# Banded first dilated group: 128 queries by 256 keys, joined with the residue groups by partition block

## The chip, the cores and the metric

The kernel runs on all eight NeuronCores of one Trainium2 chip, two dies of four cores. Each core computes 128 of the 512 tokens of one of two sequences and exchanges nothing with the others. The time is that of the slowest core, in device microseconds; lower is better.

## The reference

Two layers over a sequence of 512 tokens, 1024 wide, in float32. Layer A has eight heads of dilated attention and four of memory attention; layer B is gated linear attention. Only the dilated attention is changed. It has three groups with dilations 1, 4 and 16. Each group has its own queries, keys and values, and all three are combined by the softmax of their log sums, which equals one softmax over all keys of the three groups:

```python
DIL_GROUPS = ((128, 1), (512, 4), (2048, 16))
s = jnp.where(valid, s + bias, NEG)        # |delta| <= C, C = window // (2 * dil) = 64
m = jnp.max(s, axis=-1, keepdims=True)
p = jnp.exp(s - m)
l = jnp.sum(p, axis=-1, keepdims=True)
o = (p / l) @ v ;  lse = m + jnp.log(l)
o = sum(softmax(lses)[g] * outs[g])        # over the three groups
```

A query of group 0 sees the keys at most 64 tokens away. A query of group 1 sees keys of its own residue modulo 4, at most 64 steps of 4 away; one of group 2, those of its residue modulo 16.

## The kernel before

**Order of work.** `program_steps()` writes one list of steps by hand. Every engine walks this list in the same order and does its share of each step; semaphores join the engines. TensorE counts a finished step in `step_done` (`after`), and whoever empties a bank counts it in `free` (`moved`); TensorE waits for `free` before it writes a bank again. Since each engine runs its own instructions strictly in program order, an instruction that waits holds all that stand behind it.

**Weights.** A float32 product is made of three fp32r matmuls of split operands (`three`, L381 to L383). Weights arrive by DMA in a ring `w_raw` of 6144 columns. ScalarE writes the high part (`w_hi`, L935), VectorE the low part (`w_lo`, L1240), into a ring of 5120 columns, in parts of 512 or 768. `parts_by_step` fixes at which step each part is made, up to 3072 columns ahead of its use.

**Units.** Queries and keys of one head and one group are one unit of seven products (A11, SUM21, DIFF, CROSS, FALL, A12, A22), which need sums of weight quarters. GpSimd makes four sums a unit (L640); they are placed in the raw ring over parts of the unit before, and so wait until that unit's last `w_lo` is made. The products use three banks in turn: A11, DIFF, FALL and A22 the same one, SUM21 and CROSS a second, A12 the third. ScalarE empties A11, SUM21, DIFF and A22 (L976), VectorE adds CROSS, FALL and A12 to what is there (L1256). After the three units of a head from head 1 on, GpSimd halves the bias table for the next head (L656).

**A head before.** Tokens lie by residue modulo 4. A head has four value tiles of 128 tokens and 384 columns (`v`, three groups together), then 21 products. In between stand the four score tiles, transposes and the value product of the head before. A score tile (`S`, L763 to L771) multiplies 128 queries of one residue with all 512 keys of group 0 (fp32r, three matmuls) and with the 128 keys of its residue in groups 1 and 2 (plain float32). VectorE adds the bias and takes the minima of the negated scores (L1457, L1459), ScalarE the exp with its sum (L944), VectorE scales (L1319, L1321). Each row holds all keys of its query, so each tile is finished by itself. Six transposes (L776) and eight fp32 matmuls of 512 columns and sixteen of 128 (each of the four and eight matmuls gives two records) make the value product (L781, L785). The high and low parts of group 0's query and key (L1037, L1416) are made at the first value tile of the next head.

## Time and profile before

| | us |
|---|---|
| three timed runs | 960.49, 961.62, 964.95; median 961.62 |
| profiled execution, first to last instruction on its slowest core (core 3) | 960.4 |
| cores of die 0 / die 1 in it, medians | 957.6 / 945.1 |
| TensorE busy | 885.9 (92%) |
| VectorE, ScalarE, GpSimd busy | 592.4, 470.2, 254.5 |

The page gives the span of the profiled execution and no separate time around it. The dilated heads fill about 141 to 692 us of the span: head 0 with the memory attention in between until about 220 us, then seven heads of equal length.

### The profile page before, as it was taken

The numbers are of one execution on the slowest core, as the hardware profiler recorded it, in microseconds if no ns is written. First come the engines' busy times: TensorE is split into PE (matmuls) and PEld (weight loads), VectorE is DVE, ScalarE is ACT, GpSimd is POOL, SyncE is SP. The second block draws the span as 40 slices with busy tenths as digits, with TensorE's granted clock in tenths as the row PEclk, the third lists the DMA queues.
The fourth block names the chain that finished last, engine by engine and source line by source line (L and its number), as shares of the span: only waits on it lengthen the run. The fifth ranks groups of instructions, "written<-read, shape, count | busy, mean of one in ns | idle before, by whom it ended". The sixth has DMA issues, their size and how long they took to land.

```text
span 960.4 us, 14175 instructions; the slowest of 8 cores (938.9 to 960.4 us)
## 1 busy us (share of the span) xinstructions
PE 885.9 (92%) x5394; PEld 793.7 (83%) x5394; DVE 592.4 (62%) x1029; ACT 470.2 (49%) x926; POOL 254.5 (26%) x151
## 2 busy tenths in 40 slices
PE   2779999999999999999999999999899989999985
PEld 0569988989899889898999989998688866888764
DVE  2977633654766566656665676667764555466965
ACT  3655434544535436344454454544743445436664
POOL 1534120410642534517325264263000100000000
PEclk9787888889999999999999999999999999999988
DMA  9122431121131131221322123121732541224562
GB/s 270 45 88 88 130 112 67 56 77 67 56 121 45 34 143 56 88 77 35 121 76 79 45 78 125 41 88 40 246 111 88 170 169 66 66 88 154 187 195 100
DMA packets 22123, 95.72 MB, mean 100 GB/s; under 512 B 2532, under 2 KB 2548, under 8 KB 21672
## 3 DMA queue, kind: packets, MB, share of 16 engines
q1 hardware_dynamic: 20304, 87.04, 26.8%
q0 software_dynamic: 1664, 7.49, 2.4%
q8 instruction: 44, 0.72, 0.3%
q10 hardware_dynamic: 88, 0.28, 0.1%
q14 instruction: 23, 0.19, 0.1%
HBM read 94.28 MB, written 0.52 MB: 99 GB/s over the span
## 4 chain that ended last, share of the span: by engine, by line
PE 69%; DVE 15%; ACT 6%; issue 5%; DMA 4%; POOL 1%; ACTq 0%; SPq 0%; DVEq 0%; POOLq 0%
PE bank L381 20%; PE bank L383 19%; PE bank L382 19%; DVE w_lo L1240 6%; PE bank L781 3%; DMA w_raw<-in_weights 3%; ACT w_hi L935 2%; PE bank L776 2%; PE bank L785 1%; POOL w_raw L640 1%; DMA b_wg<-in_wg 1%; PE bank L770 1%; PE bank L809 1%; PE bank L797 1%; DVE y L1300 1%
## 5 line engine op out<-in xcount | busy, mean ns | idle before, releaser
L1240 DVE TENSOR_TENSOR w_lo<-w_raw,w_hi 128x512 fp32r<-128x512 f32 (+1 forms) x396 | 342.6, 894 | 166.9 <-ACT w_hi L935 165.1
L640 POOL TENSOR_TENSOR w_raw<-w_raw 128x512 f32<-128x512 f32 x120 | 189.8, 1592 | 379.9 <-DVE w_lo L1240 251.0
L935 ACT ACTIVATE w_hi<-w_raw 128x512 fp32r<-128x512 f32 (+1 forms) x396 | 239.3, 642 | 86.6 <-POOL w_raw L640 58.8
L381 PE MATMUL bank<-t_hi,w_hi 128*128 128x256 f32 x480 | 142.1, 296 | 11.3 <-DVE qk L1256 7.2
L381 PE MATMUL bank<-w_hi,h_hi 128*128 128x384 f32 (+1 forms) x392 | 146.5, 374 | 6.3 <-DVE w_lo L1240 3.4
L382 PE MATMUL bank<-w_lo,h_hi 128*128 128x384 f32 (+1 forms) x392 | 141.4, 361 | 0.0
L383 PE MATMUL bank<-w_hi,h_lo 128*128 128x384 f32 (+1 forms) x392 | 141.3, 361 | 0.0
L383 PE MATMUL bank<-t_hi,w_lo 128*128 128x256 f32 x480 | 138.6, 289 | 0.0
L382 PE MATMUL bank<-t_lo,w_hi 128*128 128x256 f32 x480 | 138.5, 289 | 0.0
L381 PE MATMUL bank<-h_hi,w_hi 128*128 128x256 f32 (+1 forms) x400 | 123.7, 309 | 15.4 <-DVE h_lo L1305 8.4
L382 PE MATMUL bank<-h_lo,w_hi 128*128 128x256 f32 (+1 forms) x400 | 120.9, 302 | 0.0
L383 PE MATMUL bank<-h_hi,w_lo 128*128 128x256 f32 (+1 forms) x400 | 120.8, 302 | 0.0
L381 PEld LDWEIGHTS bank<-t_hi,w_hi 128*128 128x128 f32 x480 | 95.4, 199 | 14.3 <-DVE qk L1256 9.0
L381 PEld LDWEIGHTS bank<-h_hi,w_hi 128*128 128x128 f32 x400 | 80.2, 200 | 20.1 <-DVE h_lo L1305 10.2
L382 PEld LDWEIGHTS bank<-t_lo,w_hi 128*128 128x128 f32 x480 | 95.5, 199 | 0.1
L383 PEld LDWEIGHTS bank<-t_hi,w_lo 128*128 128x128 f32 x480 | 95.5, 199 | 0.0
L381 PEld LDWEIGHTS bank<-w_hi,h_hi 128*128 128x128 f32 x392 | 75.8, 193 | 14.8 <-issue 7.3
L382 PEld LDWEIGHTS bank<-h_lo,w_hi 128*128 128x128 f32 x400 | 80.3, 201 | 1.8
L383 PEld LDWEIGHTS bank<-h_hi,w_lo 128*128 128x128 f32 x400 | 80.0, 200 | 2.0
L382 PEld LDWEIGHTS bank<-w_lo,h_hi 128*128 128x128 f32 x392 | 76.1, 194 | 5.5 <-issue 0.3
L383 PEld LDWEIGHTS bank<-w_hi,h_lo 128*128 128x128 f32 x392 | 75.8, 193 | 5.8
L976 ACT ACTIVATE qk<-bank 128x256 f32<-128x256 f32 x96 | 36.7, 383 | 85.9 <-PE bank L383 85.9
(281 smaller groups left out, 1299.4 us busy)
## 6 DMA issues: line engine op xcount, KB each, us to landing
w_raw<-in_weights SPq DMA_DIRECT2D x83, 512.0 KB, 4.6
w_raw<-in_weights SPq DMA_DIRECT2D x52, 768.0 KB, 4.8
y<-in_xT SPq DMA_DIRECT2D x4, 512.0 KB, 9.3
y<-in_mT POOLq DMA_DIRECT2D x2, 1024.0 KB, 8.9
x<-in_xN POOLq DMA_DIRECT2D x4, 512.0 KB, 7.9
bias<-in_bias POOLq DMA_DIRECT2D x1, 1152.0 KB, 18.3
b_later<-in_later POOLq DMA_DIRECT2D x1, 576.0 KB, 4.6
b_masks<-in_masks POOLq DMA_DIRECT2D x1, 512.0 KB, 5.8
```

What stands on the lines that cost most here:

```text
L381: pe.matmul(out, a[0], b[0], start=first, stop=False, skip_group_check=True)
L382: pe.matmul(out, a[0], b[1], start=False, stop=False, skip_group_check=True)
L383: return pe.matmul(out, a[1], b[0], start=False, stop=last, skip_group_check=True)
L640: pool.tensor_tensor(out, a, b, op).then_inc(sum_done, 1)
L770: mm = pe.matmul(bank[3][:, (g - 1) * P:g * P], qk[:, 2 * g, q], qk[:, 2 * g + 1, q], start=(g == 1), stop=(g == 2), skip_group_check=True)
L776: mm = pe.transpose(bank[4 + c // 4][:, c % 4 * P:(c % 4 + 1) * P], p[r % 2][:, c * P:(c + 1) * P], ident[:])
L781: pe.matmul(z[:], v[hd % 2][:, r, 0:HD], pT0[:, r, :], start=(r == 0), stop=False, skip_group_check=True)
L785: mm = pe.matmul(z[:, q], v[hd % 2][:, r, g * HD:(g + 1) * HD], pT12[:, g - 1, q], start=False, stop=(r == NT - 1 and g == 2), skip_group_ ...
L797: mm = pe.matmul(z[:, t * NMEM:(t + 1) * NMEM], qm[:, hd, tok:tok + P], kmT[:, hd, :], start=(t == 0), stop=(t == 1), skip_group_check=True)
L935: act.activation(w_hi[:, PART_PLACE[k]:PART_PLACE[k] + PART_SIZE[k]], raw_part(k), ACT.Copy).then_inc(hi_done, 1)
L976: act.activation(out, bank[b][:, 0:width], func, **kw).then_inc(free[b], 1)
L1240: dve.tensor_tensor(w_lo[:, c], raw_part(k), w_hi[:, c].bitcast(F32), ALU.subtract).then_inc(lo_done, 1)
```

## The change

- Group 0 is taken in tiles of 128 consecutive tokens as queries and the 256 consecutive tokens around them as keys: the fp32r score matmuls have 256 columns, not 512. The tokens lie in natural order; the last tile wraps around.
- Groups 1 and 2 stay in tiles by residue. So the two halves of one row of a score tile belong to different queries. The 128 partitions are four blocks of 32, and tile u of group 0 and tile u of the residues are laid out so that the other half of any query is in the same partition of another tile. ScalarE takes the exp of each half by its own minimum; after the fourth tile VectorE and ScalarE join the halves (`join_lows`, an exp of the gaps, `join_sums`), and VectorE scales eight halves of 256 columns.
- ScalarE copies queries to this layout: group 0 while splitting it, groups 1 and 2 in four copies each (`moves_queries`). Keys of a residue are read from natural order with a step of four, and the value product of groups 1 and 2 writes the bank with a step of four.
- Values are made for two heads at a time: `v0` of 256 columns by consecutive tokens, `v12` of 512 columns by residue, both in the odd heads only. Even heads from 2 on have no value tiles.
- The split of query and key moves to the third product of the second unit of the same head, on ScalarE and on VectorE.
- Head 0 alternates its 21 products with 20 steps of memory attention. A score tile has one bank, not two, and alternates over two of them.
- The bias table has 2048 columns, not 2304. The input by tokens (`xN`) falls away; the residual is read from `xT`, and its add (L1490) has no steps.

Left out below are the access patterns of the layout (`strided`, `crossed`, `same_token`, `block_of`, `tile_home`), buffers, and the copies from the transposes' banks, which are two to four a tile where there were two.

```diff
-    for h in range(DIL_HEADS):
-        products = [p for g in range(NG) for p in unit("qk", h, g)]
-        cuts = [0, 4, 8, 12, 15, 18, 21]
-        pieces = [[("v", h, t)] for t in range(NT)] + [products[a:b] for a, b in zip(cuts, cuts[1:])]
-        for u, piece in enumerate(pieces):
-            if h == 0:
-                if u >= 4 and u % 2 == 0:
-                    steps.append(("MPV", (u - 4) // 2))
-                if 2 <= u <= 9:
-                    steps.append(("MT", u - 2))
-                if 1 <= u <= 8:
-                    steps.append(("MS", u - 1))
-            else:
-                steps += [("MPV", MEM_HEADS - 1)] if (h, u) == (1, 0) else []
-                steps += {1: [("S", h - 1, 0)], 2: [("S", h - 1, 1)], 3: [("S", h - 1, 2), ("T", h - 1, 0)],
-                          4: [("S", h - 1, 3), ("T", h - 1, 1)], 5: [("T", h - 1, 2)], 6: [("T", h - 1, 3)],
-                          7: [("PV", h - 1)]}.get(u, [])
-            steps += piece
+    memory = [("MS", 0), ("MS", 1)]
+    for i in range(2 * MEM_HEADS):
+        memory += [("MT", i)] + ([("MS", i + 2)] if i + 2 < 2 * MEM_HEADS else []) + ([("MPV", i // 2)] if i % 2 else [])
+    products = [p for g in range(NG) for p in unit("qk", 0, g)]
+    for i, p in enumerate(products):
+        steps += memory[i:i + 1] + [p]
+    for h in range(1, DIL_HEADS):
+        a, b, c = (unit("qk", h, g) for g in range(NG))
+        if h % 2:
+            m, e = h // 2, h - 1
+            keys, residues = [("v0", m, w) for w in range(NT)], [("v12", m, r) for r in range(NT)]
+            steps += [keys[0]]
+            for u in range(NT):
+                steps += [("S", e, u)] + keys[u + 1:u + 2]
+            steps += residues[:2] + [("T", e, 0)] + residues[2:3] + [("T", e, 1), ("T", e, 2)] + residues[3:] + [("T", e, 3)]
+            steps += a[:2] + [("PV", e)] + a[2:] + b + c
+        else:
+            o = h - 1
+            steps += a[:1] + [("S", o, 0)] + a[1:3] + [("S", o, 1)] + a[3:5] + [("S", o, 2)] + a[5:] + [("S", o, 3)]
+            steps += b[:5] + [("T", o, 0)] + b[5:] + [("T", o, 1)] + c[:1] + [("T", o, 2)] + c[1:3] + [("T", o, 3)]
+            steps += c[3:5] + [("PV", o)] + c[5:]
     h = DIL_HEADS - 1
     late = unit("gate", 2) + unit("gate", 3)
-    steps += late[:2] + [("S", h, 0)] + late[2:5] + [("S", h, 1), ("T", h, 0)] + late[5:8] + [("S", h, 2), ("T", h, 1)] + late[8:11]
-    steps += [("S", h, 3), ("T", h, 2)] + late[11:] + [("T", h, 3), ("PV", h)]
+    steps += late[:2] + [("S", h, 0)] + late[2:3] + [("S", h, 1)] + late[3:4] + [("S", h, 2)] + late[4:5] + [("S", h, 3)] + late[5:9]
+    steps += [("T", h, 0)] + late[9:10] + [("T", h, 1)] + late[10:11] + [("T", h, 2)] + late[11:] + [("T", h, 3), ("PV", h)]
...
+        groups, parts = ((0,), (range(0, 4), range(4, 8))) if kind == "v0" else ((1, 2), GROUPS3)
+        return "a_win", parts[key[2]], [((3 * g + 2) * DIL_W + (2 * key[1] + i) * HD, HD) for i in range(2) for g in groups]
...
-    if step[0] == "v" and step[1] > 0 and step[2] == 0:
-        return step[1] - 1
-    return DIL_HEADS - 1 if step == ("gate", LATE, A11) else None
-
-
-def later_exp(step):
-
-    return step[2] == NT - 1 and step[1] < DIL_HEADS - 1
+    return step[1] if step[0] == "qk" and step[2:] == (1, DIFF) else None
+
+
+def moves_queries(step):
+
+    if step[0] == "qk" and step[2:] == (2, SUM21):
+        return "qk", step[1], 1
+    before = STEPS[AT[step] - 1]
+    return before[:3] if before[0] == "qk" and before[2:] == (2, A22) else None
+
+
+def joins(step, ahead):
+
+    n = AT[step] - ahead
+    return STEPS[n][1] if n >= 0 and STEPS[n][0] == "S" and STEPS[n][2] == NT - 1 else None
...
+    if kind in ("S", "T"):
+        return [(2 if kind == "S" else 4) + step[2] % 2]
...
+        def tile_tokens(a, u):
+
+            turns = [(2, 2), (1, 2)]
+            if u < NT - 1:
+                return strided(a, P // 2 + u * P, *turns, (RES, QW))
+            return strided(a, SEQ - P // 2, *turns, (P // 2 - SEQ, 2), (RES, QW // 2))
...
+                elif kind in VALUES:
+                    at = step[2]
+                    tokens = slice(at * P, (at + 1) * P) if kind == "v0" else slice(at, at + RES * (P - 1) + 1, RES)
                     for key in slots_of(step):
                         for k, w in zip(slot_source(key)[1], weights(key)):
-                            mm = three(pe, z[:, 0:VW], [a[:, k, tok:tok + P] for a in h], w, k == 0, k == KC - 1)
+                            mm = three(pe, z[:, 0:slot_width(key)], [a[:, k, tokens] for a in h], w, k == 0, k == KC - 1)
                 elif kind == "S":
-                    _, hd, r = step
-                    if r == 0:
+                    _, hd, u = step
+                    if u == 0:
 
                         for j in (CROSS, A12, A22):
                             moved(pe, ("qk", hd, NG - 1, j))
                         pe.wait_ge(qkl_done, hd + 1)
-                    q = slice(r * P, (r + 1) * P)
-                    three(pe, bank[2][:], [a[:, 0, q] for a in (qk_hi, qk_lo)], [a[:, 1, :] for a in (qk_hi, qk_lo)], True, True)
+                        pe.wait_ge(q12_done, 2 * (hd + 1))
+                    three(pe, z[:, 0:2 * P], [a[:, u * P:(u + 1) * P] for a in (q_hi, q_lo)],
+                          [a[:, u * P:(u + 2) * P] for a in (k_hi, k_lo)], True, False)
                     for g in (1, 2):
-                        mm = pe.matmul(bank[3][:, (g - 1) * P:g * P], qk[:, 2 * g, q], qk[:, 2 * g + 1, q], start=(g == 1),
-                                       stop=(g == 2), skip_group_check=True)
+                        mm = pe.matmul(z[:, (g + 1) * P:(g + 2) * P], q12[:, g - 1, u * P:(u + 1) * P], k12[:, g - 1, u:SEQ:RES],
+                                       start=False, stop=(g == 2), skip_group_check=True)
                 elif kind == "T":
-                    _, hd, r = step
-                    pe.wait_ge(p_ready, NT * hd + r + 1)
-                    for c in range(6):
-                        mm = pe.transpose(bank[4 + c // 4][:, c % 4 * P:(c % 4 + 1) * P], p[r % 2][:, c * P:(c + 1) * P], ident[:])
+                    _, hd, u = step
+                    pe.wait_ge(p_ready, NT * hd + u + 1)
+                    for i, c in enumerate([1, 0, 2, 3] if u == NT - 1 else range(NT)):
+                        mm = pe.transpose(z[:, i * P:(i + 1) * P], p[:, u, c * P:(c + 1) * P], ident[:])
                 elif kind == "PV":
                     hd = step[1]
+                    moved(pe, ("T", hd, NT - 2))
                     moved(pe, ("T", hd, NT - 1))
-                    for r in range(NT):
-                        pe.matmul(z[:], v[hd % 2][:, r, 0:HD], pT0[:, r, :], start=(r == 0), stop=False, skip_group_check=True)
+                    e = hd % 2
+                    for w in range(NT):
+                        out = strided(z[:], 0, ((NT - 1) * P, 2), (1, P)) if w == 0 else z[:, (w - 1) * P:(w + 1) * P]
+                        pe.matmul(out, v0[:, w, e * HD:(e + 1) * HD], pT0[:, w * 2 * P:(w + 1) * 2 * P], start=(w == 0), stop=False,
+                                  skip_group_check=True)
                     for r in range(NT):
                         for g in (1, 2):
-                            q = slice(r * P, (r + 1) * P)
-                            mm = pe.matmul(z[:, q], v[hd % 2][:, r, g * HD:(g + 1) * HD], pT12[:, g - 1, q], start=False,
+                            at = (2 * e + g - 1) * HD
+                            mm = pe.matmul(z[:, r:SEQ:RES], v12[:, r, at:at + HD], pT12[:, g - 1, r * P:(r + 1) * P], start=False,
...
+            def exp_scores(hd, u):
+                act.wait_ge(neg_done, NT * hd + u + 1)
+                moved(act, ("S", hd, u))
+                for g in range(2):
+                    c = p[:, u, g * 2 * P:(g + 1) * 2 * P]
+                    e = act.activation(c, c, ACT.Exp, scale=-1.0, bias=low_s[:, g, u:u + 1], accum_out=sum_s[:, g, u:u + 1])
+                e.then_inc(exp_done, 1)
...
-                    act.activation(qk_hi[:], qk[:, 0:2, :], ACT.Copy).then_inc(qkh_done, 1)
+                    for u in range(NT):
+                        act.activation(tile_home(q_hi[:], u, u * P, 0), tile_tokens(query_rows(0), u), ACT.Copy)
+                    act.activation(k_hi[:, 0:SEQ], qk[:, 1, :], ACT.Copy)
+                    act.activation(k_hi[:, SEQ:], qk[:, 1, 0:P], ACT.Copy).then_inc(qkh_done, 1)
+                if moves_queries(step) is not None:
+                    _, hd, g = moves_queries(step)
+                    for j in (CROSS, FALL, A12, A22):
+                        moved(act, ("qk", hd, g, j))
+                    for u in range(NT):
+                        x = act.activation(tile_home(q12[:, g - 1, :], u, 0, P), tile_tokens(query_rows(g), u), ACT.Copy)
+                    x.then_inc(q12_done, 1)
+                if n > 0 and STEPS[n - 1][0] == "S":
+                    exp_scores(*STEPS[n - 1][1:])
+                if joins(step, 2) is not None:
+                    act.wait_ge(gap_done, joins(step, 2) + 1)
+                    act.activation(part_s, part_s, ACT.Exp).then_inc(weigh_done, 1)
...
-            def scale_probs(hd, r):
-                dve.wait_ge(exp_done, NT * hd + r + 1)
-                own.add(dve.reciprocal(rl[:, r % 2, 0:1], l[:, r % 2, 0:1]))
+            def join_lows(hd):
+
+                dve.wait_ge(exp_done, NT * (hd + 1))
+                for b in range(NT):
+                    own.add(dve.tensor_tensor(block_of(best_s, b), block_of(low_s, b), same_token(low_s, b), ALU.min))
                 own.wait()
-                dve.tensor_scalar(p[r % 2][:], p[r % 2][:], rl[:, r % 2, 0:1], None, ALU.mult).then_inc(p_ready, 1)
+                dve.tensor_tensor(part_s, best_s, low_s, ALU.subtract).then_inc(gap_done, 1)
+
+            def join_sums(hd):
+
+                dve.wait_ge(weigh_done, hd + 1)
+                own.add(dve.tensor_tensor(sum_s, sum_s, part_s, ALU.mult))
+                own.wait()
+                for b in range(NT):
+                    own.add(dve.tensor_tensor(block_of(all_s, b), block_of(sum_s, b), same_token(sum_s, b), ALU.add))
+                own.wait()
+                own.add(dve.reciprocal(all_s, all_s))
+                own.wait()
+                own.add(dve.tensor_tensor(factor_s, all_s, part_s, ALU.mult))
+                own.wait()
+                for u in range(NT):
+                    for g in range(2):
+                        c = p[:, u, g * 2 * P:(g + 1) * 2 * P]
+                        x = dve.tensor_scalar(c, c, factor_s[:, g, u:u + 1], None, ALU.mult)
+                    x.then_inc(p_ready, 1)
...
-                    dve.tensor_tensor(qk_lo[:], qk[:, 0:2, :], qk_hi[:].bitcast(F32), ALU.subtract).then_inc(qkl_done, 1)
+                    for u in range(NT):
+                        dve.tensor_tensor(tile_home(q_lo[:], u, u * P, 0), tile_tokens(query_rows(0), u),
+                                          tile_home(q_hi[:], u, u * P, 0).bitcast(F32), ALU.subtract)
+                    dve.tensor_tensor(k_lo[:, 0:SEQ], qk[:, 1, :], k_hi[:, 0:SEQ].bitcast(F32), ALU.subtract)
+                    dve.tensor_tensor(k_lo[:, SEQ:], qk[:, 1, 0:P], k_hi[:, SEQ:].bitcast(F32), ALU.subtract).then_inc(qkl_done, 1)
+                if joins(step, 1) is not None:
+                    join_lows(joins(step, 1))
...
-                    dve.tensor_tensor_reduce(p[i][:, 0:SEQ], bank[2][:], bias[:, r * SEQ:(r + 1) * SEQ], -SCALE, 3e38, ALU.add, ALU.min,
-                                             mx[:, i, 0:1]).then_inc(free[2], 1)
-                    dve.tensor_tensor_reduce(p[i][:, SEQ:], bank[3][:, 0:2 * P], bias[:, NT * SEQ:], -SCALE, 3e38, ALU.add, ALU.min,
-                                             mx[:, i, 1:2]).then_inc(free[3], 1)
-                    moved(dve, step)
-                    dve.tensor_tensor(nm[:, i, 0:1], mx[:, i, 0:1], mx[:, i, 1:2], ALU.min).then_inc(neg_done, 1)
+                    carrier(u)
+                    for g in range(2):
+                        c = slice(g * 2 * P, (g + 1) * 2 * P)
+                        x = dve.tensor_tensor_reduce(p[:, u, c], bank[bs[0]][:, c], bias[:, u * SEQ + g * 2 * P:u * SEQ + (g + 1) * 2 * P],
+                                                     -SCALE, 3e38, ALU.add, ALU.min, low_s[:, g, u:u + 1])
+                        x.then_inc((neg_done, free[bs[0]])[g], 1)
...
-                if n > 0 and STEPS[n - 1][0] == "S" and not later_exp(STEPS[n - 1]):
-                    scale_probs(*STEPS[n - 1][1:])
+                if joins(step, 2) is not None:
+                    join_sums(joins(step, 2))
```

## Rows read from the trace of the kernel before

**Rows 1.** page, section 4: shares of the chain that ended last
```profile
PE 69%; DVE 15%; ACT 6%; issue 5%; DMA 4%; POOL 1%; ACTq 0%; SPq 0%; DVEq 0%; POOLq 0%
```

**Rows 2.** core 3 by stretch: PE, PEld, DVE, ACT, POOL busy; clock; DMA
```profile
58.00:64.00 6.00, 5.72 (x19) 4.67 (x20) 3.48 (x7) 2.12 (x3) 0.00 (x0) 0.74 0.60 149
...
240.00:660.00 420.00, 404.52 (x2891) 382.61 (x2888) 271.04 (x458) 198.92 (x398) 186.88 (x94) 1.00 0.22 77
```

**Rows 3.** TensorE in order of time: start, us, instruction, [idle before <-releaser]
```profile
58.28 0.77 PE L381 MATMUL bank<-h_hi,w_hi 128*128 128x512 f32 x1 [4.54 <-DVE w_lo L1240]
...
250.57 0.39 PE L381 MATMUL bank<-t_hi,w_hi 128*128 128x256 f32 x1 [0.97 <-DVE qk L1256]
...
623.44 0.39 PE L381 MATMUL bank<-t_hi,w_hi 128*128 128x256 f32 x1 [0.95 <-DVE qk L1256]
```

**Rows 4.** TensorE in order of time, 235 to 246 us
```profile
235.78 0.33 PE L381 MATMUL bank<-w_hi,h_hi 128*128 128x384 f32 x1
...
238.38 0.39 PE L381 MATMUL bank<-qk_hi 128*128 128x512 f32 x1
...
239.07 0.61 PE L770 MATMUL bank<-qk 128*128 128x128 f32 x4
239.52 0.82 PE L776 MATMUL bank<-ident,p 128*128 128x128 f32 x6
240.09 0.36 PE L381 MATMUL bank<-h_hi,w_hi 128*128 128x256 f32 x1
...
240.53 0.28 PE L381 MATMUL bank<-h_hi,w_hi 128*128 128x256 f32 x1
...
245.80 0.28 PE L383 MATMUL bank<-h_hi,w_lo 128*128 128x256 f32 x1
```

**Rows 5.** TensorE in order of time, the value product of head 0
```profile
259.96 3.60 PE L781 MATMUL bank<-pT,v 128*128 128x512 f32 x8
263.40 1.95 PE L785 MATMUL bank<-pT,v 128*128 128x128 f32 x16
265.10 0.36 PE L381 MATMUL bank<-h_hi,w_hi 128*128 128x256 f32 x1
```

**Rows 6.** GpSimd in order of time
```profile
307.00 6.79 POOL L640 TENSOR_TENSOR w_raw<-w_raw 128x512 f32<-128x512 f32 x4 [19.79 <-DVE w_lo L1240]
...
324.51 6.47 POOL L656 TENSOR_SCALAR bias<-bias 128x2304 f32<-128x2304 f32 x1
...
386.94 6.47 POOL L656 TENSOR_SCALAR bias<-bias 128x2304 f32<-128x2304 f32 x1
```

**Rows 7.** VectorE in order of time
```profile
307.48 3.48 DVE L1240 TENSOR_TENSOR w_lo<-w_raw,w_hi 128x512 fp32r<-128x512 f32 x2
...
319.32 0.69 DVE L1240 TENSOR_TENSOR w_lo<-w_raw,w_hi 128x512 fp32r<-128x512 f32 x1 [1.47 <-ACT w_hi L935]
...
323.67 1.42 DVE L1240 TENSOR_TENSOR w_lo<-w_raw,w_hi 128x512 fp32r<-128x512 f32 x1
...
329.62 1.45 DVE L1240 TENSOR_TENSOR w_lo<-w_raw,w_hi 128x512 fp32r<-128x512 f32 x1
...
392.12 1.38 DVE L1240 TENSOR_TENSOR w_lo<-w_raw,w_hi 128x512 fp32r<-128x512 f32 x1
```

**Rows 8.** VectorE by line and shape: count, busy us, mean ns, idle
```profile
L1240 DVE TENSOR_TENSOR w_lo<-w_raw,w_hi 128x512 fp32r<-128x512 f32 x364 | 309.7, 882 | 133.6 <-ACT w_hi L935 132.0
...
L1416 DVE TENSOR_TENSOR qk_lo<-qk,qk_hi 128x1024 fp32r<-128x1024 f32 x8 | 16.0, 2000 | 1.4 <-ACT qk_hi L1037 1.4
...
L1462 DVE TENSOR_TENSOR small<-small 128x1 f32<-128x1 f32 x32 | 6.2, 193 | 3.7 <-DVE small L1459 0.5
...
L1569 DVE TENSOR_SCALAR b_memP<-b_memP,small 128x256 f32<-128x256 f32 x4 | 1.1, 350 | 0.0
```

**Rows 9.** groups of ScalarE's instructions by line and shape
```profile
L1037 ACT ACTIVATE qk_hi<-qk 128x1024 fp32r<-128x1024 f32 x8 | 8.4, 1048 | 0.0
L1101 ACT ACTIVATE p<-bank,small 128x256 f32<-128x256 f32 x16 | 7.4, 470 | 11.4 <-DVE small L1468 11.4
```

192 lines of the change are left out of this document (103 added, 89 removed).

## The prediction

> **What bounds the kernel now.** I read the chain of waits first: 69% of it is matmuls, 15% VectorE, so TensorE sets the end [rows 1]. Then busy time by stage: in 240 to 660 us, where heads 1 to 7 run, TensorE is busy 404.5 of 420 us at full clock, VectorE 271, ScalarE 199, GpSimd 187 [rows 2]. Only 15.5 us of that stage are TensorE's waits, so a gain must come from fewer matmul columns. A head lasts (623.44 - 250.57) / 6 = 62.1 us; each holds a wait of about 0.96 us for a product's add on VectorE (`qk` L1256), which frees a bank [rows 3].
>
> Bars of matmuls overlap, so I take costs from start to start. An fp32r matmul of 256 columns takes 0.12 us (44 of them from 240.53 to 245.80), of 384 0.173 (15 from 235.78 to 238.38), of 512 0.23. A score tile is 0.69 us for its three wide matmuls and 0.45 for four records of plain fp32; its six transposes 0.57 [rows 4]. A head's value product takes 3.44 us for the eight records of 512 columns, 1.70 for the sixteen of 128 [rows 5].
>
> **What the change takes from TensorE.**
> - Scores: three matmuls of 256 columns, not 512: 0.69 - 0.36 = 0.33 us a tile. Transposes: four for six, 0.19 us. 0.52 x 32 tiles = 16.6 us.
> - Value product: eight records go from 512 to 256 columns: 1.72 us x 8 heads = 13.8 us.
> - Values: 32 tiles x 24 x 0.173 = 133 us become 16 x 24 x (0.12 + 0.23) = 134: +1 us.
>
> Sum: 29 us less on the engine that sets the end. VectorE and ScalarE get fewer score columns but more small operations; both stay well under the stage's length. What decides is where those stand in their queues.
>
> **What it puts in VectorE's queue.** TensorE uses three banks in turn for a unit's seven products. The seventh (A22) needs the bank of the fifth (FALL), which VectorE's add frees. Products are 12 x 0.12 = 1.43 us apart, so A22 is due 8.6 us after the unit's start. The add's small margin shows in today's 0.96 us. Two blocks now stand before it in the second unit (group 1) of a head: in every head the split of query and key (six subtractions, moved there from the value phase), and in the even heads 2, 4 and 6, which have no value phase, also the join (minima, sums, factors, eight scalings).
>
> The price of these hangs on GpSimd. A `w_lo` takes 0.69 us alone. While GpSimd sums weights it takes 1.4, and two in succession took 3.48: each waited for a whole sum [rows 6, 7]. The bias operation tells more. It runs 6.47 us; a `w_lo` that starts at 329.62 ends at 331.07, 0.09 us after the bias operation, and one that starts at 392.12 at 393.50, again 0.09 after it [rows 6, 7]; all seven bias operations of the trace look like this. At half speed the end would not follow the other engine's. So I read an exclusive turn: an operation of VectorE with two inputs in SBUF waits until GpSimd's running instruction is done, and the two engines alternate. Adds from a bank are not held (0.4 us each, whatever GpSimd does).
> The Trainium skill, "SBUF — State Buffer", "SBUF: two separate sides", calls the shared port pair "an exclusive lock, not a bandwidth split"; the two rows agree, and by the other reading, half speed, the time would be that of rival 1.
>
> Today the bias operation starts after the third unit's sums, as TensorE enters the 5.1 us value product, and VectorE has nothing to do but wait; it costs one `w_lo`. The change moves the value product away from there and puts split and join in front of it. GpSimd sums for the third unit from some 3.3 us into the second one (after the `w_lo` of A22; four sums take 6.79 us [rows 6]), so the bias operation begins at about 10 us and holds 6.47 x 8/9 = 5.75 us, for fewer columns.
>
> - Odd heads, from the second unit's start. ScalarE's high parts: two products 2.9, evacuation and one `w_hi` 1.0, six copies of 1024 columns together 1.6 (1.05 as one [rows 9]): VectorE can split at 5.5. Its lock users up to FALL's add are six subtractions and two `w_lo`, eight, against three sums and the bias operation. With alternation the bias comes in between. Split pieces and sums to about 10, one `w_lo` and an add to 11, bias to 16, the second `w_lo` and FALL's add to 16.8: a wait of 16.8 - 8.6 = 8.2 us. If every piece got by before the bias: 5.5 + 1.9 (the split, by its 2.00 us mean for 1024 columns [rows 8]) + 2 x 0.7 + 0.7 = 9.5, a wait of 0.9. I take 6.5, nearer the rows on the lock. x 4 = 26 us.
> - Even heads. VectorE: last minimum and exps 2.3 (an exp 0.47 [rows 9]), minima 0.8 (a small one 0.19 [rows 8]), four `w_lo` 2.8, sums and factors 1.6, eight scalings 2.2 (0.35 each, some 0.27 from start to start [rows 8]), split 1.9, two adds 0.7: 12.3 us with GpSimd idle, against a due time of 9.4 (8.6 and the first transposes): a wait of 2.9. With GpSimd's sums and bias interleaved, 10 us more less what lies in gaps: 20 to 21, a wait of 11 to 12. I take 9.5. x 3 = 28.5 us.
> - Clock. After 4.54 us idle the stretch 58 to 64 us ran at a granted 0.74, a mix of the 1.2 and 2.4 GHz levels: 6 x 0.26 = 1.6 us [rows 2, 3]. Seven such waits; not all reach that length: 1.0 each, 7 us.
> - Score tiles of the same three heads wait for the last queries' four copies, with one product as cover: 1.0 us each (0 to 1.5), 3 us.
> - Head 0: memory tiles stand closer together; VectorE waits there for two exps of 0.47 in each of eight. 0 to 7.5, I take 2. Head 7's transposes follow the join closely: 0 to 5, I take 1.5.
> - Joins of heads 0, 2, 4, 6 run under 33 us of values, where VectorE and GpSimd are both light: nothing. Without this cover each would cost what an even head does.
>
> Waits after: 26 + 28.5 + 7 + 3 + 3.5 = 68 us, in place of 15.5.
>
> **The sum.** -29 + (68 - 15.5) = +23.5 us. The profiled span is 960.4 us, the median of the timed runs 961.6, 1.2 above it. 960.4 + 23.5 + 1.2 = **985 us**.
>
> **Strides.** No matmul of before reads or writes with a step. Now the sixteen residue records of a value product write every fourth column of the bank, the residue keys are read with a step of four, and v12's stationary tiles too. Between nothing (plain fp32 already takes 1.70 / 16 = 0.11 us for 128 columns, twice the fp32r time a column, which may leave room) and double: 1.70 x 8 = 13.6 us, for the keys 0.45 x 32 = 14.4. A stationary load twice as slow still fits under a 0.23 us matmul. I take nothing, by the slow records.
> The Trainium skill, "PSUM — Partial Sum Buffer", Specifications (TRN2), gives PSUM 8-byte lines and says that any non-contiguous pattern slows matmuls significantly; by it the sum would be the 999 us of rival 3. No run here shows it yet.
>
> **Rivals.**
> 1. The other side, faster: VectorE is slowed but not shut out, and its pieces slip between GpSimd's instructions. Waits of 3 x 5 in even heads and 4 x 2 in odd, 1.5 for the clock, 8 small: 32.5. -29 + 32.5 - 15.5 = -12: **950 us**. It decides below 44.5 us of waits in all. For it: small pieces need little of a gap, and `w_lo` has a mean of 0.88 us, nearer 0.69 than 1.8 [rows 8]. Against: the ends at the bias operation's.
> 2. Half gives back what was won, waits of 40 to 49 us: **961 us**, no change to be told.
> 3. Strided output at double time on top of the forecast: 985 + 13.6 = **999 us**. For it: the page's rule. Against: the plain-fp32 records' pace.
> 4. Waits hardly longer than today, 15 us, as no queue comes late: -29, **932 us**. Against: the 0.96 us that a much shorter queue costs today.
>
> That the matmuls don't get shorter is hardly a rival: 256 columns at 0.12 us stand in the trace by the hundred.
>
> **Chances.** Forecast 0.40 (its own range 970 to 1000), rival 1 0.28, rival 2 0.14, rival 3 0.12, rival 4 0.06. Half a percent is about what a measurement can tell from no change. Faster by more: rivals 1 (but 0.01) and 4, 0.33; within: rival 2 and 0.01, 0.15; slower: 0.52. Range: from the fast rival with some room, 938, to the slow one with some, 1003.
>
> **What would show it.** In the changed profile score matmuls 0.12 us apart, four transposes in 0.38 us, a value product of 1.72 + 1.70; 3.4 for its sixteen records is rival 3. TensorE's longest waits should be on VectorE's product add late in a head's second unit, 6 to 8 us in heads 1, 3, 5, 7 and some 10 in 2, 4, 6, with the bias operation beside them and a subtraction of VectorE that ends just behind it. Waits of 2 and 5 us in the same places are rival 1. If they stand on `w_lo` instead, or before the scores, my step on the queue is wrong. TensorE's busy time should fall by about 29 us; a smaller fall means the columns were not on it. A time under 966 us makes the forecast wrong.

## The result and the profile after

The changed kernel takes 1018.11 us (median of four runs, 1016.65 to 1020.12) against 963.29 us for the kernel before, measured beside it (median of 960.49, 961.62, 964.95 and 989.89): a ratio of 1.0572, 95% interval 1.0552 to 1.0592. The forecast was 985, at most 1003. The sign was right and the size was not: 55 us slower where 23.5 were forecast. In some executions of any kernel a few of the eight cores are granted a lower clock and take longer, so the ratios leave these out as far as they can be told, and where a range or a pair of times is given below it is of the fastest executions.

The page after, busy time and shares of the chain, beside [rows 1]:

```profile
PE 886.2 (87%) x5330; PEld 808.7 (80%) x5330; DVE 606.7 (60%) x1157; ACT 497.1 (49%) x1142; POOL 232.3 (23%) x151
...
PE 61%; DVE 20%; ACT 9%; issue 6%; DMA 4%; POOL 0%; ACTq 0%; SPq 0%; DVEq 0%; POOLq 0%
```

TensorE's share of the chain fell from 69 to 61%, VectorE's rose from 15 to 20. TensorE's busy time did not fall by 29 us, as the prediction wanted for a sign that the columns were on it: it is 886.2 us where it was 885.9. The balance below shows why: the columns went, and slower matmuls took their place. TensorE's waits in order of time, one pair of heads (start, us of the instruction, [idle before <-releaser]), beside [rows 3]:

```profile
264.73 0.58 PE L406 MATMUL bank<-t_hi,w_hi 128*128 128x256 f32 x1 [6.15 <-DVE k L1339]
...
311.51 1.08 PE L826 MATMUL bank<-ident,p 128*128 128x128 f32 x4 [7.22 <-DVE p L1423]
316.85 0.58 PE L406 MATMUL bank<-t_hi,w_hi 128*128 128x256 f32 x1 [1.70 <-DVE k L1339]
```

The first is the A22 of an odd head's second unit, forecast at 6.5 us. The other two, 8.9 us together, are the even head's, forecast at 9.5. The larger of them stands at the head's first transposes, which wait for the join's scaling (L1423), and only 1.70 us stand at the product add, where the prediction had all of it. These waits come again in each pair of heads. A pair, from one value product to that two heads on, now takes 140.0 to 140.7 us on core 3, where it took 124 to 125. VectorE and GpSimd beside these waits (start, us, instruction):

```profile
255.16 3.41 DVE L1520 TENSOR_TENSOR q_lo<-qk,q_hi 128x128 fp32r<-128x128 f32 x4 [0.77 <-ACT k_hi L1107]
258.49 4.11 DVE L1522 TENSOR_TENSOR k_lo<-qk,k_hi 128x512 fp32r<-128x512 f32 x1
...
303.04 6.21 DVE L1414 TENSOR_TENSOR small<-small 32x8 f32<-32x8 f32 x4
...
309.72 1.38 DVE L1423 TENSOR_SCALAR p<-p,small 128x256 f32<-128x256 f32 x1
```

```profile
258.38 5.40 POOL L705 TENSOR_SCALAR bias<-bias 128x2048 f32<-128x2048 f32 x1
...
305.60 5.36 POOL L705 TENSOR_SCALAR bias<-bias 128x2048 f32<-128x2048 f32 x1
```

A subtraction of 512 columns, 0.67 us where nothing is beside it (e1 below), takes 4.11; it was issued 0.11 us into GpSimd's bias operation. Of the four additions of eight columns two, of 1.2 us each, stand beside weight sums of GpSimd, and the last, 3.57 us, beside the bias operation. The scaling behind them, one input in SBUF and 0.3 to 0.4 us elsewhere, takes 1.38 and ends 0.14 us behind the bias operation's end.

What the forecast missed is in the granted clock of the same core (window: length, busy us of PE, PEld, DVE, ACT, POOL, then clock, DMA share and GB/s):

```profile
258.50:264.70 6.20, 0.08 (x1) 0.00 (x0) 6.20 (x8) 0.57 (x1) 5.29 (x1) 0.82 0.00 0
264.70:269.20 4.50, 4.47 (x21) 4.47 (x22) 2.08 (x4) 0.90 (x2) 0.00 (x0) 0.50 0.47 147
311.40:316.80 5.40, 3.65 (x16) 3.38 (x16) 5.40 (x17) 1.37 (x3) 0.00 (x0) 0.50 0.00 0
316.80:320.30 3.50, 3.45 (x17) 3.45 (x17) 1.53 (x3) 0.48 (x2) 0.00 (x0) 0.50 0.00 0
```

After each long wait TensorE runs at 0.50, the 1.2 GHz level: here for 4.5 us in the odd head and for 8.9 us, with a further wait inside, in the even one (3.6 and 8.4 at the least in the other heads). Matmuls of 256 columns stand 0.213 us apart there, not 0.12.

**The balance.** I added TensorE's starts, start to next start, by kind of step, from the same product of the memory queries (101.89 us before, 101.37 after) to the start of head 7's value product (685.23, 734.45), core 3 in both, us:

| | before | after | change |
|---|---|---|---|
| score matmuls fp32r / transposes / value products' eight records | 23.3 / 22.8 / 24.1 | 11.7 / 17.9 / 12.1 | -28.5 |
| values | 141.8 | 141.4 | -0.4 |
| memory steps (keys, values, scores, outputs) | 40.1 | 35.9 | -4.2 |
| value products' sixteen records | 11.9 | 11.9 | 0 |
| residue scores (four records a tile) | 13.0 | 22.8 | +9.8 |
| products of 256 columns | 285.5 | 306.4 | +21.0 |
| waits | 20.9 | 72.8 | +51.9 |
| sum | 583.3 | 633.1 | +49.8 |

From head 7's value product to the end it is 5.3 us more (275.2 and 280.5). The eight records of head 7's own value product lie there too; they fell from 5.2 to 1.8 us, so the rest of the end took 8.7 us more. The memory steps got shorter because core 3 ran at a mean clock of 0.80 from 80 to 220 us in the profile before; that is not of the change. The products took less on core 5 of the same execution, which had a clock of 0.990: 280.8 us. Against it, matmuls over 0.18 us apart carry 20 of the 25.6 us added, nearly all at half clock; the other 6 stand just ahead of and just behind waits (36 waits behind a product where there were 15), where the last matmul drains and the next one starts anew.

### The profile page after: what moved, and what is told of

It reads as the page before. It is cut to its first block, busy times and chain, and to the rows that moved or that the text cites. A ratio compares the mean times of both kernels' runs of the same rounds, so it can differ in the third digit from the quotient of the medians.

```text
span 1014.9 us, 14434 instructions; the slowest of 8 cores (1006.0 to 1014.9 us)
## 1 busy us (share of the span) xinstructions
PE 886.2 (87%) x5330; PEld 808.7 (80%) x5330; DVE 606.7 (60%) x1157; ACT 497.1 (49%) x1142; POOL 232.3 (23%) x151
## 4 chain that ended last, share of the span: by engine, by line
PE 61%; DVE 20%; ACT 9%; issue 6%; DMA 4%; POOL 0%; ACTq 0%; SPq 0%; DVEq 0%; POOLq 0%
PE bank L406 18%; PE bank L407 17%; PE bank L408 17%; DVE w_lo L1323 5%; ACT w_hi L989 3%; DMA w_raw<-in_weights 2%; DVE small L1414 2%; DVE k_lo L1522 2%; PE bank L820 2%; DMA b_wg<-in_wg 1%; PE bank L839 1%; PE bank L834 1%; PE bank L826 1%; DVE q_lo L1520 1%; ACT q L1113 1%
## 5 line engine op out<-in xcount | busy, mean ns | idle before, releaser
L1323 DVE TENSOR_TENSOR w_lo<-w_raw,w_hi 128x512 fp32r<-128x512 f32 x412 | 317.6, 801 | 264.1 <-ACT w_hi L989 262.2
L689 POOL TENSOR_TENSOR w_raw<-w_raw 128x512 f32<-128x512 f32 x120 | 175.2, 1470 | 450.6 <-DVE w_lo L1323 441.7
L989 ACT ACTIVATE w_hi<-w_raw 128x512 fp32r<-128x512 f32 x412 | 242.4, 627 | 54.5 <-POOL w_raw L689 34.4
L406 PE MATMUL bank<-w_hi,h_hi 128*128 128x512 f32 (+1 forms) x392 | 148.2, 378 | 7.1 <-DVE w_lo L1323 5.5
L407 PE MATMUL bank<-w_lo,h_hi 128*128 128x512 f32 (+1 forms) x392 | 141.7, 362 | 0.0
L408 PE MATMUL bank<-w_hi,h_lo 128*128 128x512 f32 (+1 forms) x392 | 141.4, 361 | 0.0
L408 PE MATMUL bank<-h_hi,w_lo 128*128 128x256 f32 (+1 forms) x400 | 121.9, 305 | 0.0
L406 PEld LDWEIGHTS bank<-w_hi,h_hi 128*128 128x128 f32 x392 | 91.1, 232 | 14.6 <-issue 9.1
L408 PEld LDWEIGHTS bank<-w_hi,h_lo 128*128 128x128 f32 x392 | 91.0, 232 | 5.7
L407 PEld LDWEIGHTS bank<-w_lo,h_hi 128*128 128x128 f32 x392 | 91.3, 233 | 5.3
L1001 ACT ACTIVATE p<-p,small 128x256 f32<-128x256 f32 x64 | 32.0, 501 | 54.5 <-DVE small L1563 54.5
```

What stands on the lines that cost most here:

```text
L406: pe.matmul(out, a[0], b[0], start=first, stop=False, skip_group_check=True)
L407: pe.matmul(out, a[0], b[1], start=False, stop=False, skip_group_check=True)
L408: return pe.matmul(out, a[1], b[0], start=False, stop=last, skip_group_check=True)
L689: pool.tensor_tensor(out, a, b, op).then_inc(sum_done, 1)
L989: act.activation(w_hi[:, PART_PLACE[k]:PART_PLACE[k] + PART_SIZE[k]], raw_part(k), ACT.Copy).then_inc(hi_done, 1)
L1001: e = act.activation(c, c, ACT.Exp, scale=-1.0, bias=low_s[:, g, u:u + 1], accum_out=sum_s[:, g, u:u + 1])
```

## The experiments

They ran on three chips (e1 to e4, e5 to e12, e13 to e15), each beside the kernel before, whose median was 952 to 954 us on every one of them. Theory: VectorE's split and join stand in front of product adds, and each operation of VectorE with two inputs in SBUF is held while GpSimd's instruction runs; the waits cost their half clock besides. Rivals: sharing at half speed; VectorE's queue too long by itself; the strides.

**e5, the change again.**

> The changed kernel as it is, beside the experiments and on their chip. Every theory: a ratio of 1.057 to the kernel before (1007 us where that takes 953), unless part of the slowdown of the first measurement belonged to its chip: in the stretch of the output projection (740 to 800 us) TensorE's granted clock was 0.89 there against 0.97 to 1.00 before, some 6 us.

Measured: 1017.38 us, ratio 1.0658 (1.0611 to 1.0705); its two fastest executions 1013 and 1014. The ratio is above the first one, because the kernel before is faster on this chip: all its cores have a mean clock of 0.97 or more, where core 3 of the profile before had 0.945. I compare with 1013 to 1014 below.

**e1, the bias operation left out.**

```diff
-pool.tensor_scalar(bias[:], bias[:], 0.5, None, ALU.mult).then_inc(bias_next, 1)
+pool.tensor_scalar(bias[:, 0:1], bias[:, 0:1], 0.5, None, ALU.mult).then_inc(bias_next, 1)
```

> GpSimd's halving of the bias (2048 columns, 5.4 us, seven times) is cut to one column; the other 2047 stay unhalved, everything else is the changed kernel. Theory A (VectorE is shut out while GpSimd's instruction runs): the 4.1 us k_lo of the odd heads falls to 0.7 and the 6.2 us sum adds of the even heads to 0.7, so the wait on the add falls from 6.15 to about 2.7 us in odd heads and 7.2 + 1.7 to about 3.4 in even ones: 4 x 3.4 + 3 x 5.5 = 30 us, and with shorter waits most of the half-clock stretches (4.5 and 8.9 us, some 5.8 us a pair of heads lost) go too: 970 to 990 us. Rival B (a shared port at half speed): each bias operation costs VectorE 2.7 us, 7 x 2.7 = 19 us, the clock stays: about 998. Rival C (the waits are the length of VectorE's own queue): 1012 or more.

Measured: 986.02 us, ratio 1.0347 (1.0328 to 1.0367). VectorE and then TensorE in order of time:

```profile
255.11 3.41 DVE L1520 TENSOR_TENSOR q_lo<-qk,q_hi 128x128 fp32r<-128x128 f32 x4 [0.77 <-ACT k_hi L1107]
258.45 0.67 DVE L1522 TENSOR_TENSOR k_lo<-qk,k_hi 128x512 fp32r<-128x512 f32 x1
```

```profile
261.25 0.39 PE L406 MATMUL bank<-t_hi,w_hi 128*128 128x256 f32 x1 [2.71 <-DVE k L1339]
...
303.10 1.08 PE L826 MATMUL bank<-ident,p 128*128 128x128 f32 x4 [2.76 <-DVE p L1423]
308.45 0.38 PE L406 MATMUL bank<-t_hi,w_hi 128*128 128x256 f32 x1 [1.93 <-DVE k L1339]
```

`k_lo` fell from 4.11 to 0.67 us and the odd head's wait from 6.15 to 2.71, as the theory had it. At half speed `k_lo` would have taken 1.3 us beside the operation, not 4.11: that rival falls. The even head keeps 4.7 of 8.9 us, where 3.4 were expected. 28 us of the loss were the bias operation (1014 to 986; the ratios, 1.065 and 1.035, say the same across the two chips).

**e2, the bias operation moved.** In odd heads behind the first unit's sums, in even heads behind the third unit's `w_lo` of A12.

```diff
 for g in range(NG):
     sum_weights("qk", h, g)
-if h >= 1:
...
+    if h >= 1 and g == (0 if h % 2 else 2):
...
+        moved(pool, ("S", h - 1, NT - 1))
+        if h % 2 == 0:
+            pool.wait_ge(lo_done, PART_AT[("qk", h, 2, A12)] + 1)
...
+        pool.tensor_scalar(bias[:], bias[:], 0.5, None, ALU.mult).then_inc(bias_next, 1)
```

> Nothing left out. GpSimd halves the bias after the first unit's sums in odd heads (TensorE is then in the value tiles) and after the w_lo of the third unit's A12 in even heads. Theory A: nearly what leaving the operation out gives, 975 to 995 us, if the new places have no w_lo that TensorE is waiting for; each bias operation then holds one w_lo at most. Rival (the operation costs wherever it stands, as w_lo comes every 0.9 us all the time): no faster than 1008.

Measured: 989.39 us, ratio 1.0381 (1.0364 to 1.0397). Moving it gives all but 3 us of what leaving it out gives. It was the place that cost, not the work. At its new places the operation still holds a `w_lo`, issued 0.3 to 2.4 us into it, and that shows what kind of hold it is. VectorE and GpSimd on core 3:

```profile
314.93 1.79 DVE L1324 TENSOR_TENSOR w_lo<-w_raw,w_hi 128x512 fp32r<-128x512 f32 x1 [2.54 <-ACT w_hi L990]
```

```profile
312.55 5.37 POOL L706 TENSOR_SCALAR bias<-bias 128x2048 f32<-128x2048 f32 x1 [11.53 <-issue]
```

This `w_lo` ends at 316.72, 1.2 us before the bias operation's bar. So does each of the 56 held in this run (seven on each of eight cores), whenever it was issued, and so does `k_lo` in the changed kernel; the held addition of eight columns, 0.5 us shorter, ends 1.7 us before it. VectorE waits until a fixed point of GpSimd's instruction and then runs at its full pace; a shared pace would end later for a later start.

**e7, the split moved to the third unit.** VectorE's six subtractions stand behind its products DIFF, CROSS, FALL and A12; the third query goes to row 2 of `qk`, so row 0 can stay.

> VectorE's six subtractions of query and key stand after the product adds of the head's third unit instead of ahead of the second unit's third product (and ScalarE's copies of the group 1 query one product earlier, so that row 0 stays); GpSimd's bias operation stays where the change has it. Theory (place in the queue, times the lock): in odd heads the bias operation then stands beside w_lo of the second unit only; one w_lo is held by about 4 us, a wait of 2 to 4 us instead of 6.15; in even heads the wait on the first transposes stays (7.2 us, the join's small sums are what is held) and the one behind it, 1.70, goes. With less half clock: 4 x 4 + 3 x 2 = 22 us less. Rival (the split is not what the adds wait for): no change.

Measured: 1007.81 us (the two fastest executions 998 and 999), ratio 1.0472 (1.0435 to 1.0510): 16 us less, where 22 were expected. The bias operation now holds a `w_lo` of the second unit:

```profile
257.88 3.80 DVE L1323 TENSOR_TENSOR w_lo<-w_raw,w_hi 128x512 fp32r<-128x512 f32 x1
```

and four subtractions of 128 columns stand beside the third unit's sums, 0.8 to 1.2 us each where 0.3 is their time alone. The wait moved with the work: 1.0, 0.9 and 2.8 us in place of 6.15.

**e8, e9, e10, all of it together.** Bias operation and split moved, scalings of the even heads' joins spread, residue keys stored by residue so that TensorE reads them in a row, first score tile one product later. e9 has the subtractions at the first three products of the third unit and the even heads' transposes later; e10 also the exps and the join one product later.

```diff
-... q12[:, g - 1, u * P:(u + 1) * P], k12[:, g - 1, u:SEQ:RES],
+... q12[:, g - 1, u * P:(u + 1) * P], k12[:, g - 1, u * P:(u + 1) * P],
...
-                for u in range(NT):
...
+                for u in range(1 if hd in (1, 3, 5) else NT):
+                    scale_tile(u)
```

The keys are written with a step instead, and tiles 1 to 3 are scaled behind later products.

> Nothing left out. Together: the bias operation moved as in e2, the split in the third unit as in e7, the scalings of the even heads' joins spread (one tile at the join, one after each of three later products), the residue keys stored residue by residue so that they are read in a row (written with a step by ScalarE and VectorE), and the first score tile after two products instead of one. If the waits, the half clock and the keys' step are all of the loss: savings of 7.3 us per pair of heads stay against 2 to 4 us of small waits, so 940 to 950 us where the kernel before takes 953. Rival (something else of the change costs, 10 us or more): 960 to 970.

> Nothing left out. As e8, but the split's six subtractions stand at the first three products of the third unit, ahead of GpSimd's sums there (in e8 they stood beside the sums, each 0.8 to 0.9 us instead of 0.3, and left a wait of 3.19 us in odd heads), and the transposes of even heads one to three products later. Theory (what costs is how many of VectorE's two-input operations stand beside GpSimd's sums): the 3.19 and the 2.62 + 2.22 us waits fall below 1 each, with their half clock some 10 us a pair of heads less than the changed kernel's 141: 955 to 970 us. Rival (the pieces cost as much wherever they stand, VectorE is full): 985 as e8.

> e9, and ScalarE's exps of a score tile and the join one product later, so that ScalarE's copy out of a product's bank does not stand behind an exp that waits for VectorE's minimum (in e8 TensorE waited 1.40 and 1.03 us for such copies in every even head). Theory (queue position on ScalarE too): 2 to 3 us less per even head than e9, 6 to 9 us in all. Rival (the wait passes to VectorE's add, which stands behind the minima): as e9.

Measured: 987.04, 988.58 and 988.01 us, ratios 1.0348, 1.0378 and 1.0345; their fastest executions 985.4, 983.6 and 982.4. All three expectations missed: nothing gained beyond e2 but some 5 us. The 3.19 us wait of e8 did not fall in e9, it was 3.56, so moving the subtractions within the third unit did not free it; why was not taken apart. I had expected e8 to reach 940 to 950 and e9 955 to 970; neither did, and no version beats the kernel before.

**e3, residue keys read in a row**, in the changed kernel (other keys, same work), and **e11**, e9 with the step kept.

> The two plain fp32 products of a score tile read 128 keys in a row instead of every fourth (other keys, so other scores; same count and size of work). Theory (the step of 16 bytes in SBUF slows the read): four records fall from 0.71 to 0.45 us from start to start, 0.26 x 32 = 8.4 us: 1006 to 1010 us. Rival (the 0.71 us are the switch from fp32r to plain fp32 and back): 1018, unchanged.

> e9, but the residue keys stay in order of tokens and TensorE reads every fourth, as in the change. Theory: where the waits are short, the step costs its full (0.35 + 0.11) x 32 = 14.7 us over e9; in e3 only some 7 of them showed, because TensorE waited for VectorE afterwards. Rival: 7 us or less here too.

TensorE's residue records by line, mean ns of one, after and then e3:

```profile
L820 PE MATMUL bank<-k,q 128*128 128x128 f32 x128 | 34.3, 402 | 0.0
```

```profile
L820 PE MATMUL bank<-k,q 128*128 128x128 f32 x128 | 19.5, 274 | 0.0
```

A tile's four records take 0.71 us from start to next start with the step and 0.36 without. So the step costs TensorE 0.35 us a tile and about 0.1 in the matmul behind it, 10 to 15 us in 32 tiles. Of the time only a part came back: e3 took 1007 and 1009 us in its fastest executions (median 1015.51, ratio 1.0625, 1.0540 to 1.0711), 4 to 7 less than e5. The long waits stayed at 6.15 and 7.21 us, and two more came between the even head's score tiles, 1.40 us for a copy of ScalarE and 0.47 for an add. In e11 the step cost nothing measurable over e9 (983.6 and 984.8 against 983.6 to 989; 991.74 median, ratio 1.0324), a miss for the theory of full price. Where TensorE waits soon after, the step hides in the wait; e15 below shows it where TensorE hardly waits.

**e12, value product's output in a row.**

```diff
-pe.matmul(z[:, r:SEQ:RES], v12...
+pe.matmul(z[:, r * P:(r + 1) * P], v12...
```

> The changed kernel, but the sixteen residue records of each value product write 128 columns in a row of the bank instead of every fourth (columns land in other places, same count and size). Theory (plain fp32 records hide the stepped write): 275 ns a record and 1.70 us for sixteen as before, the same time as the changed kernel, 1012 to 1017. Rival (rival 3 of the prediction): 13.6 us less.

Measured: 1014.21 us, ratio 1.0625 (1.0594 to 1.0656), its three fastest 1012 to 1015: as e5. The records, of after and then of e12, are word for word the same row:

```profile
L839 PE MATMUL bank<-pT,v 128*128 128x128 f32 x128 | 15.6, 275 | 0.0
```

```profile
L839 PE MATMUL bank<-pT,v 128*128 128x128 f32 x128 | 15.6, 275 | 0.0
```

Rival 3's stepped write costs nothing here.

**e4 and e6, filler matmuls against the clock.** 24 and 28 matmuls of 512 columns into bank 6 ahead of the long waits; in e4 those of the odd heads stood, by my mistake, behind the wait.

> TensorE gets matmuls of 512 columns into the idle bank 6 ahead of each of the seven long waits: 24 (5.6 us) before the A22 of the second unit of odd heads, 28 (6.5 us) before the first transposes in even heads; their result is overwritten. Theory (the clock falls because TensorE idled): the waits' ends stay where they are, but the 4.5 and 8.9 us after them at a granted clock of 0.50 run at or near 1.00: 4 x 2.2 + 3 x 3.6 = 20 us less, 996 to 1002 us. Rival (the half clock after the waits is not from the idling, or little of it is lost): 1015 to 1020.

> As e4, but the 24 matmuls of 512 columns now stand ahead of the wait for the bank in odd heads (in e4 they stood behind it and added 8.4 us each). Theory (idling lowers the clock): the FALL add still comes at the same time, the odd heads' next product runs at 0.12 us a matmul and not 0.213, 2.2 us less in each; the even heads as in e4, where the stretch behind the first transposes ran at 0.96 instead of 0.50 but the stretch behind the next add did not. In all 4 x 2.2 + 3 x 1.5 = 13 us below the changed kernel. Rival: the same time as the changed kernel, the clock falls all the same.

e4: 1036.75 us, ratio 1.0897 (1.0852 to 1.0943), a miss: the misplaced filler ran 8.4 us, most of it at the lower clock, on top of each odd head's wait. e6: 1009.92 us, ratio 1.0587 (1.0556 to 1.0618). In e6, around the odd and the even head's waits:

```profile
259.00:265.40 6.40, 5.75 (x27) 4.45 (x25) 6.40 (x8) 0.63 (x1) 5.48 (x2) 1.00 0.00 0
265.40:269.20 3.80, 3.78 (x31) 3.78 (x32) 2.19 (x4) 1.51 (x4) 0.00 (x0) 1.00 0.54 157
...
316.00:320.00 4.00, 4.00 (x24) 4.00 (x23) 1.79 (x4) 1.76 (x6) 0.00 (x0) 0.57 0.02 4
```

With the odd head's wait filled, the clock behind it stays at 1.00 where it was 0.50: the idle time before it is what lowers it. But e6 is only 4 us under e5, not 13. In the even head the faster TensorE just arrived earlier at the next late add (3.3 us of wait, 1.7 before) and idled there. So half clock between two waits on VectorE costs less than it looks.

**e13, e14, e15, GpSimd taken out.** Every weight sum and bias operation is cut to one column, in the changed kernel, in the kernel before, and in the changed kernel with keys in a row.

```diff
-pool.tensor_tensor(out, a, b, op).then_inc(sum_done, 1)
+pool.tensor_tensor(out[:, 0:1], a[:, 0:1], b[:, 0:1], op).then_inc(sum_done, 1)
```

> The changed kernel with every sum of weights and every bias operation of GpSimd cut to one column (the other columns stay as they are, so products and scores are of other numbers; the order, the waits and all other engines' work are the same). Theory (the lock is the whole of the added waits): w_lo falls to 0.69 us everywhere, the waits on VectorE in odd heads go from 6.15 to under 1 and in even heads from 8.9 to the 2.9 us that VectorE's own queue asks for, 40 us of waits and most of the 20 us of half clock less: 950 to 960. Rival (VectorE's queue itself is too long): above 985, as with the bias operation alone away.

> The same cut in the kernel before. It says what GpSimd's share costs there. Theory: its waits in the head stage are 15.5 us and most of them short adds, so 5 to 12 us less than before: 942 to 948. If e13 is then still above this run, the change loses by something else than the lock: the keys' step (9.8 us) and the longer queue.

> e13 with the residue keys read in a row (other keys), as in e3. Theory: with the waits gone the step's whole price shows, 10 to 14 us under e13, and the kernel is then below e14 by what the change saves in columns less the queue: 935 to 945. Rival: 7 us or less under e13, as in e3, and not below e14.

Measured: e13 943.94 us (935 to 947), ratio 0.9892 (0.9823 to 0.9961); e14 932.63 us, ratio 0.9784 (0.9751 to 0.9817); e15 935.57 us, its fastest execution 928.05. e13 and e14 are both faster than was expected (950 to 960 and 942 to 948).

The medians hide a part of this, as in every execution of e14 two or more cores had a mean granted clock near 0.95. Among the cores at 0.97 or more the longest takes 916.8 us in e14, 933.4 in e13's fastest execution, 926.3 in e15's, and up to 952.0 in the kernel before on this chip. The changed kernel's longest core takes 1011.5 and 1012.4 in its two fastest executions of e5. So GpSimd's share costs the changed kernel some 78 us and the kernel before some 35 (by the medians it would be 70 and 21). The difference, 43 us, is most of the 60 by which the change loses on these chips. The other 17 are what lies between e13 and e14, where GpSimd does next to nothing.

From 240 to 500 us of e14 TensorE never waits:

```profile
240.00:500.00 260.00, 260.00 (x1870) 248.27 (x1870) 131.56 (x288) 124.60 (x253) 17.47 (x57) 1.00 0.23 80
```

In e13 all that is left of the long waits is the even head's:

```profile
295.54 0.58 PE L406 MATMUL bank<-t_hi,w_hi 128*128 128x256 f32 x1 [2.25 <-DVE k L1339]
```

That is VectorE's own queue; the prediction had worked out 2.9 us for it with GpSimd idle. The odd head's is 0.57. `w_lo` means, by line and shape, in e13 and in after:

```profile
L1323 DVE TENSOR_TENSOR w_lo<-w_raw,w_hi 128x512 fp32r<-128x512 f32 x412 | 276.0, 699 | 264.3 <-ACT w_hi L989 262.8
```

```profile
L1323 DVE TENSOR_TENSOR w_lo<-w_raw,w_hi 128x512 fp32r<-128x512 f32 x412 | 317.6, 801 | 264.1 <-ACT w_hi L989 262.2
```

The mean hardly tells: 0.10 us on 412 instructions is 42 us of VectorE's time, but the 78 us came from a few instructions ahead of which TensorE stood.

Even with no hold and no step the change does not win. A pair of heads takes 118.55 us in e14, on all eight cores; 123.4 in e13; 119.6 in e15 (most pairs; a few of e13 are at 121.9 and of e15 at 121.1). Two things follow. The step costs 3.8 us a pair once TensorE hardly waits: 0.47 us for each of its eight score tiles, the full price read from e3, 13 us in seven heads, though the fastest executions are only 7 us apart. And e15 stays 1.0 us a pair above e14. Per pair the change saves 7.3 us of columns (eight tiles of 0.52, two value products of 1.72, less 0.25 for the values). Against that stand six waits in e15, 6.3 us together (four of 0.4 to 1.2 us on ScalarE's copies, 0.57 and 2.25 us on adds), and about 1.6 us of drain and restart by the 0.27 us a wait worked out below; e14 has no wait there.

## Why the prediction was right and wrong

1. **Columns, -29 us: right.** Score matmuls, transposes, value products and values gave -28.9 together, with seven of the eight value products. The 256-column matmuls stand 0.12 us apart, four transposes take 0.35.
2. **The mechanism: right; its place: right in odd heads, half right in even ones.** VectorE is shut out while GpSimd's instruction runs, and the split and the join stand in that queue; e1, e2 and e13 show it. In odd heads the wait is on the add of FALL, as forecast. In even heads 7.22 of the 8.9 us stand at the transposes, on the join's scalings, and what the bias operation held there was a small addition, not a subtraction. The prediction's proof was weaker than it looked: it read the exclusive turn from a `w_lo` that ends 0.09 us after the bias operation. In the changed kernel `k_lo` ends 1.2 us before the end of that bar, as every subtraction of 512 columns in e2 does; why one issued 5.1 us into the longer operation of the kernel before ended behind it is open. And a scaling, with one input in SBUF, is held too, which the prediction left out. The Trainium skill, "SBUF — State Buffer", "SBUF: two separate sides", has the losing engine fully blocked, for the whole instruction. The 4.11 us of `k_lo` agree with the block; the release 1.2 + 0.67 = 1.9 us before the end of the bar does not agree with the whole instruction, as far as GpSimd's bars in the profile can be trusted.
3. **Wait sizes, odd 6.5 and even 9.5: right** (6.15, and 7.22 + 1.70), with some luck: 6.5 was a choice between 0.9 and 8.2, and its working let the bias operation hold VectorE to its end, 5.75 us, where it held for 3.4. All waits came to +51.9 us against +45.5 (68 less 7 for the clock, less 15.5). Head 0 was too small: 6.8 us of waits where I took 2.
4. **Clock, 1.0 us a wait, 7 in all: the step that failed.** The products took 21.0 us more. I had one row of the kernel before for it, 4.54 us of idling followed by a stretch at 0.74, 1.6 us lost [rows 2, 3], and cut even that to 1.0 because "not all reach that length". All seven did, at 6.13 to 7.22 us. The odd head then ran up to 4.5 us at 0.50, 2.2 us lost; the even head up to 8.9, as a second wait fell inside. In all, matmuls at half clock cost the products some 20 us more than before, against the 7 of the sum. And each wait adds about 0.27 us of drain and restart (36 waits, 9.8 us), which no term held.
5. **Strides, nothing: wrong for the keys.** The stepped read cost 9.8 us of TensorE in this trace, inside my bound of 14.4, and e13 against e15 shows 3.8 us a pair of heads. I argued from the slow pace of plain fp32 records to both strides; it holds for the write (e12) and not for the read (e3). The stepped stationary tiles of the values cost nothing: their matmuls of 512 columns stand 0.235 us apart, where 0.23 was taken. The Trainium skill, "SBUF — State Buffer", Specifications (TRN2), gives SBUF 16-byte lines that want two hits each for full bandwidth; a step of four float32 hits each once, and 402 against 274 ns agree. The Trainium skill, "PSUM — Partial Sum Buffer", Specifications (TRN2), which the prediction weighed, says that a stepped write slows matmuls significantly; 275 and 275 ns do not show it, and there the measurement decides.
6. **End of the kernel, nothing: +5.3 us**, or +8.7 beside the value product of head 7. In 740 to 800 us core 3's clock was 0.89, and a wait on `w_lo` behind head 7 grew from 3.35 to 5.46 us. e5 has 1.00 in that stretch on six of eight cores and 0.97 on the others, so the clock there is not the change's doing; the wait was not taken apart.
7. **The base.** The profile of before ran its memory steps at 0.80 on core 3; -4.2 us came back there by itself.

Added up: 23.5 forecast, +6.4 waits, +14.0 clock and restarts, +9.8 keys, +0.1 columns, -4.2 memory steps, +5.3 end, -0.5 for the different start of the balance: 54.4, the spans differ by 54.5. Waits and columns together were good to 7 us; what was taken at 1 us a wait (the clock) or at nothing (restarts, keys) made up 24.

The range should have held it: its upper end, 1003, had the strides' bounds in it only once (13.6 of 28) and no bound for the clock.

## What to carry to other kernels

Price a wait of TensorE as three things: its length, the stretch at half clock behind it (up to 4.5 us here, 8.9 with a second wait inside), and a quarter of a microsecond of drain and restart. Before moving small VectorE work ahead of a deadline, look at what GpSimd runs in that window: its single long instruction can hold a 0.67 us subtraction for 3.4 us, and seven such places cost 28 us here, about as much as all the columns saved. Keep float32 operands that TensorE streams from SBUF in a row; a stepped write to PSUM was free here.

## What the runs showed that I had not expected

- The long bias operation (bar of 5.4 us) held VectorE's two-input operations until 1.9 us before the end of its bar: `k_lo` ran 258.49 to 262.6 with the bar's end at 263.8. A scaling with one input was held until 0.14 us behind the end.
- Filling an idle TensorE kept the clock at 1.00 but gained 4 us of the 20 spent at half clock.
- Without GpSimd the kernel before gains some 35 us, though its waits in the head stage were 15.5 us in all: 118.55 us a pair of heads against 124.
